# Rows of three large weight matrices at a pitch of 17 KB in device memory in place of 16 KB

### What is the reference?

```python
h = rmsnorm(x, norm_mix_g)
proj = h @ w_in                                   # 2048 x (2048 + 832)
z_a, c_q, c_kv, k_rope = jnp.split(proj, SPLIT_POINTS, axis=-1)
out_a = gmlp_mixer(z_a, ...)
out_b = mla_mixer(c_q, c_kv, k_rope, ...)
x = x + jnp.concatenate([out_a, out_b], axis=-1) @ w_out
xb = rmsnorm(x, norm_ffn_g)
q = (xb @ w_q).reshape(t, 8, 2, 128)              # peer_w_q, 2048 x 2048
s = jnp.einsum('thpd,hpnd->thpn', q, subkeys)     # then top 16 of 16 x 16 sums, per head
u = u_tab[experts]                                # 128 rows of 2048 for each token
a = jax.nn.gelu(jnp.einsum('thkd,td->thk', u, xb))
x = x + jnp.einsum('thk,thkd->td', g * a, v_tab[experts])
```

### What was edited?

The host adds 256 float32 (1 KB) of zeros behind the 4096 float32 of each partition's row, for the three matrices that are loaded in pairs. A row starts 17 KB after the one before it in place of 16 KB, so a block of a pair is 128 rows with gaps and no longer one stretch of 2 MB. The loads take the first 4096 elements of each row; destination, amount, order and number of transfers stay. The two half loads of the last pair of `w_pq` read the same padded array without a change in their text.

```diff
--- before.py
+++ after.py
@@ -66,6 +66,7 @@
 
 
 SLOTS = 14
+PAD = 256
 N_LAT, N_UQ, N_UKV, N_Z, N_OUT, N_Q = KD // 2, Q_RANK // P, KV_RANK // P, KD, KD, KD
 LAT0 = 0
 UQ0 = LAT0 + N_LAT
@@ -306,15 +307,15 @@
                 sp.dma_start(ring[:, at:at + 2, :].rearrange("p s n -> p (s n)"), src).then_inc(slot_in[at], 16)
 
             for n in range(0, N_Z, 2):
-                load_pair(Z0 + n, d["w_z"][n // 2])
+                load_pair(Z0 + n, d["w_z"][n // 2][:, 0:2 * D])
             sp.dma_start(ws[:, :, :], d["ws"]).then_inc(S["ws_in"], 16)
             for n in range(0, N_OUT, 2):
-                load_pair(OUT0 + n, d["w_out"][OUT_ORDER[n] // 2])
+                load_pair(OUT0 + n, d["w_out"][OUT_ORDER[n] // 2][:, 0:2 * D])
 
             sp.wait_ge(S["w_used"], OUT0)
             sp.dma_start(subkeys, d["subkeys"]).then_inc(S["sub_in"], 16)
             for n in range(0, N_Q - 2, 2):
-                load_pair(Q0 + n, d["w_pq"][n // 2])
+                load_pair(Q0 + n, d["w_pq"][n // 2][:, 0:2 * D])
             for a in range(2):
                 n = Q0 + N_Q - 2 + a
                 sp.wait_ge(*freed(n - SLOTS))
@@ -1264,6 +1265,9 @@
     def pairs(w):
         return np.ascontiguousarray(w.reshape(-1, 2, P, D).transpose(0, 2, 1, 3)).reshape(-1, P, 2 * D)
 
+    def padded(w):
+        return np.pad(pairs(w), ((0, 0), (0, 0), (0, PAD)))
+
     def two(w, n):
         return np.ascontiguousarray(w.reshape(-1, 2, P, n).transpose(0, 2, 1, 3)).reshape(-1, P, 2 * n)
 
@@ -1271,11 +1275,11 @@
     w_pq = peer_w_q[0].reshape(D, HALVES, GW)
     shared = {
         "w_lat": np.ascontiguousarray(two(w_in[0][:, 2 * GW:], LAT).reshape(-1, 2, P, 2 * LAT).transpose(0, 2, 1, 3)).reshape(-1, P, 4 * LAT),
-        "w_z": pairs(np.ascontiguousarray(w_in[0][:, :2 * GW])),
+        "w_z": padded(np.ascontiguousarray(w_in[0][:, :2 * GW])),
         "w_uq": mla_w_uq[0].reshape(N_UQ, P, HEADS * QK),
         "w_ukv": mla_w_ukv[0].reshape(N_UKV, P, D),
-        "w_out": pairs(w_out[0]),
-        "w_pq": pairs(np.concatenate([two(np.ascontiguousarray(w_pq[:, h]), GW) for h in range(HALVES)])),
+        "w_out": padded(w_out[0]),
+        "w_pq": padded(np.concatenate([two(np.ascontiguousarray(w_pq[:, h]), GW) for h in range(HALVES)])),
         "subkeys": np.ascontiguousarray(peer_subkeys[0].reshape(2 * HEADS, NKEYS, P).transpose(2, 0, 1)),
         "rows": np.concatenate([
             np.repeat(np.eye(QUADS, dtype=np.float32), T, axis=1), norm_ffn_g[0].reshape(QUADS, -1),
```

### What does the profiler show before the change?

One profiled execution on the slowest core, in us unless ns is written; L12 is line 12 of the kernel. 1 busy time (PEld: TensorE's weight loads), 2 busy tenths in 40 slices (PEclk: granted clock), 3 DMA queues, 4 the chain that ended last, 5 costly groups with the idle time before them and its releaser, 6 DMA issues. The chain is left out here.

```text
span 395.4 us, 4540 instructions; the slowest of 8 cores (392.2 to 395.4 us)
## 1 busy us (share of the span) xinstructions
PE 288.2 (73%) x1657; PEld 113.2 (29%) x1657; DVE 186.0 (47%) x521; ACT 72.5 (18%) x197; POOL 75.5 (19%) x94
## 2 busy tenths in 40 slices
PE   1899679999999743754765368688959796766755
PEld 0355436346232201221314222223313131210001
DVE  1650035240002202465846979999998784430001
ACT  1500323212002000002003142234213232210000
POOL 2000020000004000000321232223235554333000
PEclk9999969899899985778566555555578966555558
DMA  8999999999999999999999999999999999999994
GB/s 246 324 336 340 348 343 346 333 342 332 351 355 333 330 339 342 346 340 336 334 346 332 336 338 322 300 306 327 318 316 337 345 336 343 347 338 343 320 308 170
DMA packets 15886, 129.73 MB, mean 328 GB/s; under 512 B 2367, under 2 KB 3007, under 8 KB 4035
## 3 DMA queue, kind: packets, MB, share of 16 engines
q1 hardware_dynamic: 6048, 65.93, 49.1%
q0 software_dynamic: 9520, 63.35, 47.7%
q10 hardware_dynamic: 296, 0.16, 0.2%
HBM read 132.93 MB, written 0.26 MB: 337 GB/s over the span
## 5 line engine op out<-in xcount | busy, mean ns | idle before, releaser
L779 DVE CUSTOM_DVE_ANT_0 sq<-ring,psum 128x1024 f32<-128x1024 f32 x64 | 75.4, 1216 | 21.4 <-DMA ring<-in_peer_u,idx 16.4
L1127 PE MATMUL psum<-xt,ht 96*128 96x512 bf16 x128 | 56.6, 552 | 17.7 <-DVE dot L779 14.1
L1198 PE MATMUL psum<-ring,ht 128*32 128x512 f32 x240 | 49.5, 911 | 15.5 <-DMA ring<-in_peer_v,idx_v 15.5
L405 POOL DMA_INDIRECT ring<-in_peer_u,idx x32 | 30.2, 944 | 108.9 <-DVE idx L802 65.9
L865 PE MATMUL psum<-ring,xt 128*32 128x256 f32 x256 | 24.9, 548 | 22.9 <-DMA ring<-in_w_pq 22.9
L402 POOL DMA_INDIRECT ring<-in_peer_v,idx_v x30 | 29.9, 996 | 51.0 <-DVE dot L779 25.3
L1019 PE MATMUL psum<-ring,ht 128*128 128x512 f32 x64 | 33.6, 651 | 0.0
L1127 PEld LDWEIGHTS psum<-xt,ht 96*128 96x128 bf16 x128 | 9.5, 112 | 62.5 <-DVE dot L779 45.8
L897 PE MATMUL psum<-ring,ht 128*128 128x320 f32 x64 | 23.3, 489 | 0.0
L517 ACT ACTIVATE dot_act<-dot 128x1 f32<-128x1 f32 x32 | 9.4, 294 | 70.4 <-DVE dot L779 70.4
L1188 PEld LDWEIGHTS psum<-early 128*128 128x128 f32 x64 | 16.2, 285 | 20.9 <-issue 15.2
(11 more groups left out here) (238 smaller groups left out, 306.4 us busy)
## 6 DMA issues: line engine op xcount, KB each, us to landing
ring<-in_w_z SPq DMA_DIRECT2D x8, 2048.0 KB, 28.3
ring<-in_w_out SPq DMA_DIRECT2D x8, 2048.0 KB, 15.6
ring<-in_w_pq SPq DMA_DIRECT2D x7, 2048.0 KB, 39.0
ring<-in_w_lat SPq DMA_DIRECT2D x4, 1664.0 KB, 21.7
ring<-in_w_uq SPq DMA_DIRECT2D x4, 768.0 KB, 32.3
xt<-in_xt SPq DMA_DIRECT2D x2, 1024.0 KB, 10.4
ring<-in_w_ukv SPq DMA_DIRECT2D x2, 1024.0 KB, 36.5
ring<-in_w_pq SPq DMA_DIRECT2D x2, 1024.0 KB
```

Source lines behind the costliest of these rows:

```text
L405: G.indirect_dma_start(ring[:, (G0 + g) % SLOTS, :], None, d["peer_u"], bass.IndirectOffsetOnAxis(idx[:, half, pair:pair + 1], 0)).then_in ...
L779: V.tensor_tensor_reduce(junk[:, cs], ring[:, use % SLOTS, cs], psum[:, 4 + 2 * a:6 + 2 * a, :].rearrange("p b n -> p (b n)"), 1.0, 0.0, A ...
L1127: ins = MM(bank[4 + j], pick_row[0:PARTS * T, n % PAIRS].rearrange("p a n -> p (a n)"), x_rows[0:PARTS * T, QC * j:QC * (j + 1)], start=Tr ...
L1198: ins = MM(psum[T * j:T * (j + 1), 2, :], coefs[:, n, :], w[:, :, j, :], start=n == 0, stop=n == TILES - 3)
```

### How long did it take before?

| | |
|---|---|
| median time of 3 runs | 396.67 us (395.69 to 397.0) |
| span of the profiled execution, slowest core (core 5) | 395.4 us |
| spans of the eight cores | 392.2 to 395.4 us |
| TensorE busy | 288.2 us (73%) |
| VectorE busy | 186.0 us (47%) |
| ScalarE, GpSimd busy | 72.5 us (18%), 75.5 us (19%) |
| moved by the core's DMA engines | 129.73 MB, mean 328 GB/s |
| packets | 15886, of them 4035 under 8 KB |

### Did it help?

Run time stayed within half a per cent, down by 0.31%.

The changed kernel took 395.68 us (median), the kernel before beside it 396.65 us. The ratio is 0.9969, with a 95% interval of 0.9955 to 0.9984: about 1.2 us less, small but clear of zero. The ratio leaves out the executions in which one die ran slower as a whole, so it isn't the quotient of the two medians.

A forecast was written before the change was run, and what follows sets the result against it. Transfers were taken to bound the kernel almost from end to end, the three matrices' 50.3 MB taking 147 us at 342 GB/s. With nothing added or removed, 396.7 us stayed unchanged: forecast 396.3 us, range 391.5 to 400.5.

The forecast's parts named there:

- the bound and the path: Whole kernel: transfers bound it; the change alters only the rate of 50.3 MB, 147 us at 342 GB/s; everything behind moves along.
- way to faster: Loads of the three matrices: wider pitch spreads colliding cores and engines, 2% of rate, 3 us, 393.7 us; faster by over 0.3%: 0.33.
- the step from equal rates to no effect: Loads and gathers: three address patterns at 336 to 344 GB/s look like a shared limit, so no change, 396.3 us.
- likeliest case: Whole kernel: time within 0.3% of before, chance 0.42; forecast 396.3 us.
- the way to slower: Loads of the three matrices: gaps break long stretches, rate falls to 336, 3 us more, 399.4 us; slower by over 0.3%: 0.25.
- the reason given for a gain: Loads of the three matrices: eight cores with 16 engines each, stepping by the same power of two, collide a little.

### Why no change was forecast and a small gain came

**The main cause.** With rows 17 KB apart the loads land a little earlier while all eight cores load, and everything behind the weights waits for them. The bytes come at nearly the same rate. But a transfer signals its landing in 16 parts, and its data may be used only after the last; what shrinks is mostly the lag of this last part behind the mean of the 16. In the kernel before that lag was 2.6, 3.2 and 3.7 us for the three matrices, in the changed kernel 1.8, 1.8 and 2.3 us, while a matrix that wasn't changed had 1.9 and 1.8 us. The first pair of padded rows landed 1.0 us earlier and a late one (the sixth pair of the last matrix) 1.9 us, though 60 MB had been moved only 0.5 us earlier. As a mean of the cores the last weights were then issued 2.0 us earlier, the first gather 1.7 us and the store 1.6 us. The whole kernel gained as much: ratio 0.9969 (0.9955 to 0.9984), 1.2 us, and on another chip 0.9954 (0.9930 to 0.9979), 1.9 us.

With nothing but the loads of the three matrices, at three pitches in turns within one execution, a pass over their 50.3 MB took 0.9 to 1.3 us longer at 16 KB than the mean of the 17 KB passes around it, and the lag of the last part was the larger one at 16 KB in each turn.

**How far the pitch is shown as the cause.** With the same bytes added behind the last row and the rows left at 16 KB, the whole kernel's ratio was 1.0011 (0.9988 to 1.0035). That speaks against the size and place of the arrays as the cause. But it ran on a chip where the padded kernel was not run and where the pitch hardly changed the loads alone, its own lags in the three matrices at 16 KB were small (2.2, 1.7 and 2.4 us), and in the passes in turns each pitch had copies of its own at other places. So the pitch is the likely cause, and the places are not ruled out.

**Right: the bound and the path.** The prediction said that transfers bound the kernel, that the change can act only through the loads of the 50.3 MB, and that what these gain moves everything behind them. The times above bear this out. Its way to faster, 3 us for a rate 2% higher, had the sign right, at 1.6 to 2.5 times the measured size, and took the gain to be one of rate.

**Wrong: the step from equal rates to no effect.** The prediction took 344, 340 and 342 GB/s for rows 16 KB apart, beside 336 for two other patterns, as a sign that the pitch costs nothing. Such lines can't carry that. Between the cores of one execution the rate of a stretch differed from 335 to 344 GB/s, and the patterns compared differ in packet size and stage; the stretch read as that of the gathers also holds the last weights, which landed until about 203 us. They rule out a loss of several per cent, and 0.3% of the kernel is what decides here. And a rate doesn't tell how late the last part of a transfer lands, which is where most of the gain was. The comparison that could see it is pitch against pitch with the same packets in one execution, in turns.

**Near by size, not by mechanism.** The forecast of 396.3 us came close because the effect is small. Its likeliest case, a time within 0.3% of before, had a chance of 0.42; the gain measured 0.31%, with an interval of 0.16 to 0.45%, so it lies on that border.

**Wrong in the same step: the way to slower.** The fear was that gaps break stretches that the memory serves well, and cost 3 us. The passes at 32 KB, with gaps as large as the rows, were the fastest in each turn (150.3 us against 150.7 at 17 KB and 152.1 at 16 KB in the third).

**Half wrong: the reason given for a gain.** Steps of one power of two were said to collide. At a large pitch the times are as if they did: with eight cores loading, rows 512 KB apart came at 300 to 313 GB/s and rows 516 KB apart at 341 to 343. The Trainium skill, in "DMA: Bandwidth & Descriptors" under Latency and other measured facts, has the same pattern, a loss at pitches that are large powers of two that a few KiB of padding undo; the 516 KB stage agrees. But between 16 and 32 KB it is not the power of two, since 32 KB is one and lost nothing. Why the parts of a transfer from a stretch without gaps land less evenly stays open. The same place of the Trainium skill offers laying tiles out contiguously as a cure; the contiguous blocks here avoided the large loss, but a pass over them took 0.6 to 0.9% longer than over padded ones.

**What the limit is.** The prediction left open whether the engines or the memory's total set the rate. One core alone had 428 to 429 GB/s with loads of the same shape, where eight had 333 to 343 each at the pitches without the loss at 512 KB: it is what the cores share. By the Trainium skill, "HBM Reference", Specifications (TRN2), two cores share a stack, about 358 GB/s for each, and a core streaming alone reaches about 425; the 428 agrees, and the 340 is 5% under its share. On one core the four pitches from 16 to 516 KB agreed within 1 GB/s, so none of them cost anything where the memory was not the limit.

**Not settled.** With 192 loads one behind the other and no stop, 17 KB gained 0.08% of the time (1188.33 to 1187.39 us), and 32 KB 0.4%. By the traces the first seven eighths of those loads took 1030.2 and 1029.7 us, and the last eighth, which ends with an empty queue, 151.3 and 149.9 us; in the passes in turns about half of the difference lay in the last tenth of the packets. Both fit a pitch that acts on how evenly the last parts land and hardly on the rate. How much of this differs from chip to chip is open. Of the kernels that only load, the one with four pitches ran on a chip on which the padded whole kernel was measured too (1.9 us gained); there 17 KB had 0.7% more rate and a lag of 1.4 against 2.0 us, but 16 KB stood first.

### What carries over to other kernels?

Where all cores pull at the memory's limit, a layout detail can be worth a microsecond in a stage of 150 us, but it can't be read from GB/s by stretch: look at when transfers land, alternate the two layouts in one execution, and compare each stage with the stages on both sides of it. A control run should stand on the chip that shows the effect. A busy DMA share of 1.00 doesn't tell whether the core's engines or something shared is the limit; a run on one core alone does. Padding contiguous 16 KB rows went with a gain of about 1 us for 50 MB here, and padding rows 512 KB apart with some 10% of rate, with all cores at work only.

### What did the runs show of the hardware that was not expected?

- A core alone loaded at 428 GB/s and one of eight at about 340, with a DMA share of 1.00 in both.
- A pitch of 512 KB cost nothing on one core (428 against 429 GB/s) and about 10% with eight cores (300 to 313 against 341 to 343 GB/s).
- With eight cores loading, the last of a transfer's 16 landing parts lagged their mean by 1.5 to 1.9 us at a pitch of 16 KB, 1.3 to 1.5 us at 17 KB and 0.7 to 0.9 us at 32 KB, in three turns of one execution. One core alone had 0.3 us at 16 KB and 1.4 us at 17 KB.
- The first of three turns was slower than the second at each pitch: 156.4 against 153.1 us at 16 KB, 153.4 against 150.9 us at 17 KB, 152.2 against 150.0 us at 32 KB. Whether this belongs to data read for the first time or to the start of an execution is not separated.
